# Last expert's rows added to the other experts' sums by a zero-one matrix product in place of a scatter

**Trace summary.** How to read it: one execution, slowest core, us unless ns; L and a number is a source line. 1 busy time by engine, 2 the same in 40 slices (tenths; PEclk the granted TensorE clock), 3 DMA queues, 4 the chain that set the end, 5 groups by cost and what they waited for, 6 DMA issues and landing times.

```text
span 3118.0 us, 36796 instructions
## 1 busy us (share of the span) xinstructions
PE 2623.2 (84%) x13179; PEld 1795.4 (58%) x13179; DVE 2053.8 (66%) x2388; ACT 1359.9 (44%) x2079; POOL 455.1 (15%) x468
## 2 busy tenths in 40 slices
PE   5999997897958999999996679888994987777773
PEld 3778785666746777777774568765672322222221
DVE  2999997876458998999995799997753211111112
ACT  5221334535647787887785522426351221121111
POOL 0220005530023010000000110015300000000000
PEclk8999998998968999999998799999996999999997
DMA  7765210025578999999997323110258999999996
GB/s 263 241 220 176 65 42 27 14 95 194 180 274 290 385 375 380 377 380 382 371 377 258 106 71 100 48 41 14 86 186 343 403 400 402 400 402 405 401 405 261
DMA packets 257917, 766.99 MB, mean 246 GB/s; under 512 B 19118, under 2 KB 107246, under 8 KB 257806
## 3 DMA queue, kind: packets, MB, share of 16 engines
q1 hardware_dynamic: 234951, 702.10, 59.5%
q0 software_dynamic: 16160, 57.81, 6.2%
q10 hardware_dynamic: 6695, 5.60, 0.5%
HBM read 727.66 MB, written 37.78 MB: 245 GB/s over the span
## 4 chain that ended last, share of the span: by engine, by line
PE 50%; DVE 23%; DMA 12%; SPq 8%; ACT 4%; issue 2%; POOL 0%; DVEq 0%; ACTq 0%; POOLq 0%
PE PS L1016 24%; DVE cacc L1749 10%; DMA wraw<-in_exp_w_gate 7%; SPq L668 7%; PE PS L974 6%; PE PS L775 5%; PE PS L1063 4%; DVE acc L1699 3%; PE PS L795 2%; PE PS L702 2%; DVE wlow L1715 2%; PE PS L958 1%; PE PS L850 1%; DMA wraw<-in_exp_w_down 1%; DVE Y L1815 1%
## 5 line engine op out<-in xcount | busy, mean ns | idle before, releaser
L1981 DVE TENSOR_TENSOR wlo<-wr,whi 128x1408 fp32r<-128x1408 f32 (+1 forms) x427 | 593.8, 1453 | 52.7 <-ACT whi L1482 52.7
L1482 ACT CAST whi<-wr 128x1408 fp32r<-128x1408 f32 (+1 forms) x432 | 508.1, 1241 | 44.2 <-PE PS L1016 38.1
L1749 DVE SCALAR_TENSOR_TENSOR cacc<-vT,par,cacc 128x783 f32<-128x783 f32 (+1 forms) x464 | 429.1, 925 | 14.2
L1063 PE MATMUL PS<-wraw,selF 128*64 128x512 f32 (+1 forms) x1536 | 330.1, 571 | 100.7 <-DMA wraw<-in_exp_w_up 60.3
L775 PE MATMUL PS<-uhi,whigh 128*128 128x512 f32 (+1 forms) x896 | 319.7, 357 | 36.5 <-DVE wlow L1715 21.8
L775 PE MATMUL PS<-uhi,wlow 128*128 128x512 f32 (+1 forms) x896 | 314.7, 351 | 0.0
L775 PE MATMUL PS<-ulo,whigh 128*128 128x512 f32 (+1 forms) x896 | 314.4, 351 | 0.0
L1063 PEld LDWEIGHTS PS<-wraw,selF 128*64 128x64 f32 x1536 | 103.7, 138 | 318.4 <-issue 179.7
L2055 DVE TENSOR_TENSOR gB<-PS,gB 64x1408 f32<-64x1408 f32 x16 | 25.9, 1617 | 358.4 <-ACT gB L1553 358.4
L2299 POOL TENSOR_TENSOR eps<-masks 128x1 f32<-128x1 f32 x64 | 39.7, 620 | 1353.4 <-DVE idg L1975 969.4
L775 PEld LDWEIGHTS PS<-uhi,whigh 128*128 128x128 f32 x896 | 174.1, 194 | 75.4 <-issue 27.7
(11 more groups left out here) (299 smaller groups left out, 4645.1 us busy)
## 6 DMA issues: line engine op xcount, KB each, us to landing
wr<-in_exp_w_gate SPq DMA_DIRECT2D x128, 704.0 KB, 7.3
wr<-in_exp_w_up SPq DMA_DIRECT2D x128, 704.0 KB, 7.4
wr<-in_exp_w_down SPq DMA_DIRECT2D x176, 512.0 KB, 5.5
wraw<-in_exp_w_gate SPq DMA_DIRECT2D x64, 1408.0 KB, 22.8
wraw<-in_exp_w_up SPq DMA_DIRECT2D x64, 1408.0 KB, 24.4
wraw<-in_exp_w_down SPq DMA_DIRECT2D x80, 1024.0 KB, 21.0
aslot<-in_ada_w SPq DMA_DIRECT2D x44, 1024.0 KB, 8.2
whalf<-in_w_in SPq DMA_DIRECT2D x80, 512.0 KB, 4.0
```

What stands on the lines that cost most here:

```text
L1063: m = pe.matmul(dst(kk, b, w), x_[kk], wraw[:, slot + kk, f:f + w], start=first, stop=last[kk])
L1482: act.copy(whi[:, slot, 0:width], wr[:, slot, 0:width]).then_inc(S("hi_made"), 1)
L1749: chain(STT(a, vT[:, j, v0 + k + 1:v0 + k + 1 + vw], tap(k + 1), a, ALU.mult, ALU.add))
L1981: TT(wlo[:, slot, 0:width], wr[:, slot, 0:width], whi[:, slot, 0:width].bitcast(F32), ALU.subtract).then_inc(S("lo_made"), 1)
```

**Starting point.**

| | before |
|---|---|
| time, median of 3 (lowest to highest) | 3121.82 us (3120.09 to 3122.19) |
| the profiled execution: time, span | 3119.7 us, 3118.0 us |
| TensorE busy (matmul) | 2623.2 us, 84% |
| VectorE busy | 2053.8 us, 66% |
| ScalarE busy | 1359.9 us, 44% |
| GpSimd busy | 455.1 us, 15% |
| chain that ended last: PE, DVE, DMA | 50%, 23%, 12% |
| indirect DMA `y_d<-ob,ids`, issues | 32 |
| last scatter to `yt<-y_d` landed | 1692.83 to 1705.45 us; 3083.49 to 3095.17 us |

**Computes.**

```python
def expert_choice_ffn(u, router_w, w_gate, w_up, w_down):
    affinity = jax.nn.softmax((u @ router_w).astype(jnp.float32), axis=-1)
    gate, idx = lax.top_k(jnp.swapaxes(affinity, 1, 2), cap)       # cap = 64 of 512, 32 of 256
    sel = jax.vmap(lambda ub, ib: ub[ib])(u, idx)
    hdn = jax.nn.silu(jnp.einsum('becd,edf->becf', sel, w_gate)) * jnp.einsum('becd,edf->becf', sel, w_up)
    out = jnp.einsum('becf,efd->becd', hdn, w_down) * gate[..., None]
    y = jax.vmap(lambda ib, ob: jnp.zeros((n, d), ob.dtype).at[ib.reshape(-1)].add(ob.reshape(-1, d)))(idx, out)
    return y
...
x = x + g2 * rms_norm(expert_choice_ffn(u, ...), moe_post_g[i])
```

**Change tried.** The last expert of each layer is scattered no more. `y_d` holds the sums of the other fifteen, and is loaded once the fifteenth scatter has landed and the place of `yt` is free. A zero-one matrix `hh` (slot x row) is made on VectorE from the last expert's indices; `count_columns` gives it the row numbers by a matmul, (column + 1)/1024 on every partition. TensorE multiplies `hh` by `ob` (two f32 matmuls of 512 columns for each tile), and VectorE adds the products to `yt`, all tiles before the first `finish_rows`. `yt` and `xr` change places; `gpb2` is loaded once its own place is free. Cut to its core (left out: counters renamed or recounted, and waits of the second layer's first jobs):

```diff
-    xr = at("xr", [P, NT, D], X0)
-    yt = at("yt", [P, NT, D], X0 + NT * D * 4)
+    yt = at("yt", [P, NT, D], X0)
+    xr = at("xr", [P, NT, D], X0 + NT * D * 4)
...
+                sp.wait_ge(*W("scattered", 32 + 16 * (NE - 1)))
+                for p in range(len(pairs(main))):
+                    if L:
+                        sp.wait_ge(*W("pair_used", down_pair(NE - 1, 0)))
+                    else:
+                        sp.wait_ge(*W("unit_used", UNITS * NE - RING + last_slot(pairs(main)[p][1]) + 1))
+                    sp.dma_start(into(yt, p), part(y_d, p)).then_inc(S(f"yt_in{p}"), 16)
+                if L:
+                    sp.wait_ge(*W("pair_used", PAIRS * NE))
+                else:
+                    sp.wait_ge(*W("unit_used", UNITS * NE))
                 sp.dma_start(into(xr, 0), part(x1_d, 0)).then_inc(S("xr_in0"), 16)
-                sp.wait_ge(*W("scattered", 32 + 16 * NE))
-                for p in range(len(pairs(main))):
-                    sp.dma_start(into(yt, p), part(y_d, p)).then_inc(S(f"yt_in{p}"), 16)
...
+            def last_rows(L):
+                S, W, main = sem, counter(L), LAYERS[L][1]
+                slots = CL + (CC if main[0] == 0 else 0)
+                pe.wait_ge(*W("dn_free", NE + 1))
+                pe.wait_ge(*W("y_parts", 1))
+                for n, t in enumerate(main):
+                    if n >= 3:
+                        pe.wait_ge(*W("y_parts", n - 1))
+                    for h in range(2):
+                        m = pe.matmul(PS[:, last_bank(n) + h, :], hh[0:slots, t * P:(t + 1) * P],
+                                      ob[0:slots, 1, h * 512:(h + 1) * 512], start=True, stop=True)
+                    m.then_inc(S("last_rows"), 1)
...
-                    if L and n == 3:
-                        pe.wait_ge(*counter(L - 1)("dn_free", NE + 1))
+                    if L and n == 1:
+                        last_rows(L - 1)
+                        pe.wait_ge(*counter(L - 1)("y_parts", NT + 1))
...
+                def count_columns():
+                    pe.matmul(PS[:, 1, 0:P], masks[:, AVG, :], masks[:, LE, :], start=True, stop=True).then_inc(
+                        S("last_rows"), 1)
...
+                    count_columns()
                     pe.wait_ge(*W("dn_free", NE))
                     raw_down(NE - 1, 0, 6)
+                    last_rows(L)
...
                 def sum_rms(p):
-                    act.wait_ge(*W(f"yt_in{p}", 16))
+                    act.wait_ge(*W("y_parts", 2 * p + 3))
...
+                dve.wait_ge(*W("hT_done", NE))
+                dve.wait_ge(*W("last_rows", 1))
+                chain(dve.tensor_copy(lidx[0:slot_n, 0:1], idxT_u[0:slot_n, NE - 1:NE]))
+                chain(TS(lidx[0:slot_n, 0:1], lidx[0:slot_n, 0:1], 1.0, 1.0 / D, ALU.add, ALU.mult))
+                for t in main:
+                    ins = TS(lidx[0:slot_n, 1 + t:2 + t], lidx[0:slot_n, 0:1], -float(t * P) / D, None, ALU.add)
+                chain(ins)
+                for t in main:
+                    ins = TS(hh[0:slot_n, t * P:(t + 1) * P], PS[0:slot_n, 1, 0:P], lidx[0:slot_n, 1 + t:2 + t], None,
+                             ALU.is_equal)
+                ins.then_inc(S("y_parts"), 1)
+                def sum_rows(p):
+                    dve.wait_ge(*W(f"yt_in{p}", 16))
+                    for n in (2 * p, 2 * p + 1):
+                        t, b = main[n], last_bank(n)
+                        dve.wait_ge(*W("last_rows", n + 2))
+                        TT(yt[:, t, :], yt[:, t, :], PS[:, b:b + 2, :].rearrange("p b n -> p (b n)"), ALU.add).then_inc(
+                            S("y_parts"), 1)
+                for p in range(len(pairs(main))):
+                    sum_rows(p)
...
-                for e in range(NE - 4, NE):
+                for e in range(NE - 4, NE - 1):
                     scatter(e % 2, e, NE + e)
                 if L:
-                    pool.wait_ge(*W("pair_used", PAIRS * NE))
+                    pool.wait_ge(*W("pair_used", down_pair(NE - 1, 2) + 1))
                 else:
-                    pool.wait_ge(*W("unit_used", UNITS * NE))
+                    pool.wait_ge(*W("unit_used", UNITS * NE - RING + 3))
```

More of the change, by code:

```diff
@@ L313, in build @@
     sel, hs, hh = (moe(n, sh) for n, sh in (("sel", [SL, D]), ("hs", [SL, 512]), ("hh", [SL, FE])))
+    lidx = moe("lidx", [SL, 8])
     zro = at("zro", [P, D], o)
@@ L394, in rows_bank, with last_slot, last_bank @@
         return 4 * ((n // 2 + (n == len(main) - 1)) % 2)
+    def last_slot(t):
+        return (X0 + (t + 1) * D * 4 - 1 - (W0 + RING * FE * 4)) // (FE * 4)
+    def last_bank(n):
+        return 2 + 2 * (n % 3)
     def wo_order(m):
@@ L494, in count @@
         TOTAL.update({name: total for name in names.split()})
-    count(1, "pads_ready sp_abs sp_exp sp_one sp_ln a_exp da_ready wdt_ready var_taken "
+    count(2, "sp_dve")
+    count(3, "sp_act")
+    count(NT + 1, "last_rows y_parts")
+    count(1, "pads_ready da_ready wdt_ready var_taken "
              "affT_done affT_taken gi_ready giT_done")
@@ L523, in build @@
     count(NE + 1, "dn_free")
-    count(2 * NE, "settled")
+    count(2 * NE - 1, "settled")
     count(3 * NE, "hs_ready h_rows")
@@ L532, in build @@
     count(16 * NE, "sel_in")
-    count(16 * NE + 32, "scattered")
+    count(16 * NE + 16, "scattered")
     for i in range(WS):
@@ L678, in _ @@
                     raw_down(NE - 1, True)
-                    sp.wait_ge(*W("pair_used", PAIRS * NE))
                 else:
@@ L687, in _ @@
                     load_params(sp, L + 1)
-                    sp.wait_ge(*W("unit_used", UNITS * NE))
                 part = lambda d, p: d[pairs(main)[p][0] * P:(pairs(main)[p][0] + 2) * P, :].rearrange("(t p) n -> p t n", p=P)
                 into = lambda b, p: b[:, pairs(main)[p][0]:pairs(main)[p][0] + 2, :]
+                sp.wait_ge(*W("scattered", 32 + 16 * (NE - 1)))
[9 more added lines that the diff above has]
+                    sp.wait_ge(*W("unit_used", UNITS * NE))
                 sp.dma_start(into(xr, 0), part(x1_d, 0)).then_inc(S("xr_in0"), 16)
-                sp.wait_ge(*W("scattered", 32 + 16 * NE))
-                for p in range(len(pairs(main))):
-                    sp.dma_start(into(yt, p), part(y_d, p)).then_inc(S(f"yt_in{p}"), 16)
                 for p in range(1, len(pairs(main))):
@@ L1273, in _ @@
                         act.wait_ge(*W("v_made", i))
+                    elif kind == "g" and L:
+                        act.wait_ge(*counter(L - 1)("out_stored", 16 * NT))
                     if kind == "xbc" and i >= 2:
@@ L1326, in _ @@
                     if kind == "dtT":
[L1328 to L1332, removed]
+                        act.wait_ge(*W("sp_dve", 1))
+                        act.activation(dts[:, D3, :], dts[:, D2, :], ACT.Exp, scale=-1.0).then_inc(S("sp_act"), 1)
+                        act.wait_ge(*W("sp_dve", 2))
+                        act.activation(dts[:, EC, :], dts[:, D2, :], ACT.Ln).then_inc(S("sp_act"), 1)
+                        act.activation(hdrow[:, 3, :], hdrow[:, 1, :], ACT.Exp).then_inc(S("sp_act"), 1)
                     if kind == "norm":
@@ L1667, in dt_quantities @@
                     chain(TT(dtr(D1), dtr(D1), over_t(0), ALU.add))
-                    STT(dts[:, D2, :], dts[:, D1, :], -1.0, dts[:, D1, :], ALU.mult, ALU.max).then_inc(S("sp_abs"), 1)
+                    STT(dts[:, D2, :], dts[:, D1, :], -1.0, dts[:, D1, :], ALU.mult, ALU.max).then_inc(S("sp_dve"), 1)
                     chain(TS(dts[:, D1, :], dts[:, D1, :], 0.0, None, ALU.max))
-                    dve.wait_ge(*W("sp_exp", 1))
-                    TS(dts[:, D2, :], dts[:, D3, :], 1.0, None, ALU.add).then_inc(S("sp_one"), 1)
-                    dve.wait_ge(*W("sp_one", 1))
+                    dve.wait_ge(*W("sp_act", 1))
+                    TS(dts[:, D2, :], dts[:, D3, :], 1.0, None, ALU.add).then_inc(S("sp_dve"), 1)
+                    dve.wait_ge(*W("sp_dve", 2))
                     chain(TS(dts[:, WDT, :], dts[:, D2, :], 1.0, 1e-30, ALU.subtract, ALU.max))
@@ L1678, in dt_quantities @@
                     chain(TT(dts[:, WDT, :], dts[:, WDT, :], dts[:, D3, :], ALU.mult))
-                    dve.wait_ge(*W("sp_ln", 1))
+                    dve.wait_ge(*W("sp_act", 2))
                     chain(TT(dts[:, WDT, :], dts[:, WDT, :], dts[:, EC, :], ALU.mult))
                     chain(TT(dts[:, DTV, :], dts[:, DTV, :], dts[:, WDT, :], ALU.add))
-                    dve.wait_ge(*W("a_exp", 1))
+                    dve.wait_ge(*W("sp_act", 3))
                     chain(TT(dtr(DA), dtr(DTV), over_t(3), ALU.mult))
```

**Forecast.** TensorE, slower than VectorE, was taken to pace the sums; gains of 4.5 us in the first layer and 4.1 us in the second sum to 8.6 us, giving 3113.2 us, range 3108.5 to 3118 in eight cases of ten.

**Effect.** Run time stayed within half a per cent, down by 0.22%.

| | before | after |
|---|---|---|
| median of 12 runs (lowest to highest) | 3121.08 us (3119.69 to 3122.77) | 3113.90 us (3112.56 to 3118.28) |
| ratio, 95% interval | | 0.9978, 0.9971 to 0.9986 |
| span of the profiled execution | 3118.0 us | 3114.8 us |

The kernel became 7.2 us faster. The profiled execution of after is one of its slower ones (3116.53 us) and that of before one of its fastest (3119.7), so the spans differ by only 3.2 us; a second profile of the changed kernel, among the experiments, shows 7.6.

A forecast was written before the change was run, and what follows sets the result against it.

The forecast's parts named there:

- First layer: End of the first layer: six tiles at full clock and the last addition end at 1705.1, multiplies start 4.5 us earlier.
- The price: Zero-one product at clock 1.00: a full-width record takes at most 0.48 us, a tile of four about 1.9 us.
- Second layer: End of the kernel: with the product partly at half clock, the first multiply starts at 3095.3, 4.1 us earlier.
- so 1.5 tiles go slowly and the rest fast: Second layer's product: after some 4.5 us idle, TensorE gets half clock for 4.8 us, then full clock.
- The price at half clock: Zero-one product at clock 0.50: 12 matmul records took 4.8 us, so a tile takes 3.2 us.
- All sums first: Second layer: second tile added at 3091.2, then 4.2 us of squares and root give the first multiply at 3095.3.
- The other side: Both products at half clock throughout: first layer 3.3 us late, second 1.2 us early, 3124 us; any slower result given 0.05.

**Why the prediction came out as it did.**

**The main cause.** The kernel takes 3113.90 us in place of 3121.08 mainly because at the end of the first layer the scatter of the last expert and the load of its sums left the path. Between them they held ScalarE and VectorE from `ob` to the first square, 14.2 us after its start; now two tiles of product and their additions bring that square after 6.2 us, and the whole product, 10.55 us, with the last addition brings the first multiply 5.2 us earlier. With the change in the first layer alone the kernel took 3115.98 us against 3121.36, 5.4 us less. The change in the second layer alone brought 3119.99, 1.4 us less and within the uncertainty.

**The total.** 3113.2 us was forecast and 3113.9 measured. That they lie so close is in part luck. The gain was 7.2 us where 8.6 was forecast. The second layer hardly gained, and part of what it fell short was made up by a first layer that gained a little more than forecast and by some 1 us between the two places that nobody had forecast.

**First layer: forecast 4.5 us, found 4.8 to 5.2.** The mechanism was right: TensorE comes straight from the last down product and stays at clock 1.00, it paces the additions, and the multiplies wait for the last one. The price was a little high: 1.9 us a tile, read from records that overlapped, against 1.76 (10.55 us for six). From `ob` to the first multiply it took 13.1 us in every profile with the product, and 18.3 and 17.9 in the two with the scatter. About 1 us more is gained between this place and the end of the second layer's experts in three profiles (1384.2 to 1384.5 us from `ob` to `ob`, against 1390.6 in both profiles with the scatter, of which 5.2 at most is this place's). Its origin stays open.

**Second layer: forecast 4.1 us, found 0.2 to 1.4 in the traces** (from `ob` to the first multiply 17.4 and 17.8 us with the scatter; 17.2, 17.2 and 16.4 with the product). The step that failed was "so 1.5 tiles go slowly and the rest fast". I took it from the last down product, which after a pause ran 4.8 us at half clock and then at full. The zero-one product, after a pause of 4.2 us, ran all of its 13.99 us at clock 0.50 in two profiles; in a third it had 0.96 for its first 1.0 us and 0.50 from there on, 13.14 us in all. The price at half clock was a little low as well: 3.2 us a tile, against 3.5 (13.99 us for four). With four matmuls added in the pause it took 7.10 us at 1.00, and the kernel 3106.76 us against 3112.52 beside it: the granted clock, not the form of the product, was the price. The down product fills 128 rows of the array, this one 64; made 128 rows tall with zeros, it was at 0.50 for 4.9 us, then at 1.00, and took 9.51 us in the one profile taken. The forecast's step thus fits a product of 128 rows and not the one that was built; why the clock tells them apart stays open. The Trainium skill, TensorE: Matmul & The Clock Gate, section Part 1: The HAM clock gate, has "the default state is throttled, and activity releases the throttle". The low clock after the pause, and the 7.10 us at 1.00 once the pause was filled, agree; by that rule alone a TensorE that was busy for 13.99 of 14.00 us should have come to full clock, and it did not, so here the measurement decides.

**All sums first.** The forecast let the second layer's first multiply wait for the first pair's squares and root, not for the last addition. With the slow product the root of the first pair was done at 3092.9 and the multiply waited for the last addition until 3095.8. In the first layer it waited likewise, from 1701.4 to 1704.3. With the four matmuls in the pause, and so the product at full clock, the second layer's multiply did wait for the root alone.

**What was rightly left out.** The early loads cost nothing that shows: `yt` was issued at 1683.1 and 3070.7 us, well ahead of its additions, and the factor rows at 1683.3 and 3071.5. Each addition ended its wait on the product, none on a load.

**The other side.** The way to a slower kernel, half clock in both products and 3124 us, came true in one of them: for the second layer it gave 1.2 us of gain, near what was found. The first layer's product had only 0.8 us of pause ahead of it and kept clock 1.00.

**What to carry to other kernels.**

A scatter and a load that follow each other at the end of a stage can be replaced by a matmul on an idle TensorE. Here the gain then hung on the clock that TensorE was granted at that moment: 4.8 to 5.2 us of gain in the first layer, at 1.00, and 0.2 to 1.4 in the second, mostly at 0.50. Price such a product twice, from rows at either level, and look for a pause ahead of it: 3.7 us of matmuls without use in that pause were worth 5.8 us here. Do not carry the clock of one product over to another of a different form: after like pauses the 128-row products came back to full clock while they ran, the 64-row one did not.

**What the runs showed of the hardware that was not expected.**

TensorE's granted clock can stay at 0.50 under unbroken work: 13.99 us of f32 matmuls of 64 rows, busy from end to end, in two profiles. In a third it fell from 0.96 to 0.50 while the same product was running, 1.0 us after its start; whether the 4.2 us of pause before it or the product itself brought it down is not shown. The same records of 128 rows rose to 1.00 after 4.9 us (one profile), and of 64 rows kept 1.00 for 7.1 us when other matmuls ran up to 0.6 us before them.
